# A decoder step on one core: the first modulation units of the channel mixer go in pairs between the thirds of the up projection

**Profiler page.** One profiled execution on the slowest core, in us unless ns is written; L12 is line 12 of the kernel. 1 busy time (PEld: TensorE's weight loads), 2 busy tenths in 40 slices (PEclk: granted clock), 3 DMA queues, 4 the chain that ended last, 5 costly groups with the idle time before them and its releaser, 6 DMA issues.

```text
span 2978.7 us, 43073 instructions
## 1 busy us (share of the span) xinstructions
PE 2814.6 (94%) x17000; PEld 2533.9 (85%) x17000; DVE 1491.7 (50%) x2119; ACT 570.4 (19%) x809; POOL 1539.6 (52%) x1638
## 2 busy tenths in 40 slices
PE   6999999989999999999878999998889999999997
PEld 4889989879999999998866666766659999999997
DVE  3533243464444444444965565655345454454446
ACT  3312121330000000001432323232221000000002
POOL 4443342455555555556644646454136665565655
PEclk9999999989999999999989999999889999999999
DMA  5351514222222222222000000002421111111112
GB/s 216 116 163 57 150 56 129 63 84 85 71 77 70 70 75 73 70 70 80 24 33 15 18 15 25 9 24 64 123 66 44 53 46 49 49 42 49 42 49 67
DMA packets 95771, 199.92 MB, mean 67 GB/s; under 512 B 25178, under 2 KB 55258, under 8 KB 94846
## 3 DMA queue, kind: packets, MB, share of 16 engines
q1 hardware_dynamic: 93042, 196.27, 20.7%
q10 hardware_dynamic: 2640, 2.44, 0.3%
HBM read 188.07 MB, written 10.61 MB: 67 GB/s over the span
## 4 chain that ended last, share of the span: by engine, by line
PE 86%; DVE 7%; SPq 2%; POOL 2%; ACT 1%; issue 1%; DMA 1%; DVEq 0%; POOLq 0%; ACTq 0%
PE ps L676 69%; PE ps L2122 4%; PE ps L2143 3%; PE ps L635 2%; PE ps L2095 1%; PE ps L2074 1%; PE ps L657 1%; SPq L2375 1%; DVE k_rest L2303 1%; DVE neg_max L2326 1%; SPq L2378 1%; SPq L2376 1%; PE ps L2040 1%; PE ps L1507 1%; PE ps L1517 1%
## 5 line engine op out<-in xcount | busy, mean ns | idle before, releaser
L584 POOL TENSOR_TENSOR w_hi<-w_raw,ones 128x256 fp32r<-128x256 f32 x684 | 517.1, 789 | 1060.3 <-PE ps L676 836.5
L589 POOL TENSOR_TENSOR w_lo<-w_raw,w_hi 128x256 fp32r<-128x256 f32 x684 | 629.8, 952 | 13.4
L676 PE MATMUL ps<-hn_head_f,w_hi 128*128 128x344 f32 x2112 | 458.0, 323 | 8.8 <-DVE x L999 4.6
L676 PE MATMUL ps<-hn_rest_f,w_hi 128*128 128x344 f32 x2112 | 454.7, 321 | 0.0
L676 PE MATMUL ps<-hn_head_f,w_lo 128*128 128x344 f32 x2112 | 452.6, 320 | 0.0
L676 PEld LDWEIGHTS ps<-hn_head_f,w_hi 128*128 128x128 f32 x2112 | 356.7, 189 | 20.7 <-issue 15.3
L676 PEld LDWEIGHTS ps<-hn_rest_f,w_hi 128*128 128x128 f32 x2112 | 359.2, 189 | 0.3 <-issue 0.2
L676 PEld LDWEIGHTS ps<-hn_head_f,w_lo 128*128 128x128 f32 x2112 | 354.5, 188 | 0.0
L732 DVE SCALAR_TENSOR_TENSOR x<-ps,mod,x 128x688 f32<-128x688 f32 x184 | 171.8, 934 | 267.2 <-PE ps L676 267.2
L676 PE MATMUL ps<-h_head,w_hi 128*128 128x344 f32 x1056 | 237.4, 323 | 3.2 <-DVE h_tmp L1176 3.2
L676 PE MATMUL ps<-h_rest,w_hi 128*128 128x344 f32 x1056 | 233.9, 320 | 0.0
(11 more groups left out here) (427 smaller groups left out, 4530.6 us busy)
## 6 DMA issues: line engine op xcount, KB each, us to landing
w_raw<-in_w_units SPq DMA_DIRECT2D x187, 512.0 KB, 3.5
ada_raw<-in_ada_units SPq DMA_DIRECT2D x96, 512.0 KB, 4.3
ada_raw_start<-in_ada_units SPq DMA_DIRECT2D x16, 512.0 KB, 15.0
x<-in_x SPq DMA_DIRECT2D x8, 516.0 KB, 6.4
row_bcast<-row_scratch SPq DMA_DIRECT2D x4, 1032.0 KB, 6.0
out_y<-y_tiles SPq DMA_DIRECT2D x6, 688.0 KB, 3.5
state_s<-in_state_C SPq DMA_DIRECT2D x4, 1024.0 KB, 8.2
out_C_sample<-state_s SPq DMA_DIRECT2D x4, 1024.0 KB, 10.2
```

The costliest lines, as they stand in the source:

```text
L584: ins = pool.tensor_tensor(hi[s][:, k:k + 2, :], raw[u % 2][:, k:k + 2, :], ones[:, :].unsqueeze(1).to_broadcast([P, 2, P]), ALU.mult)
L589: ins = pool.tensor_tensor(lo[s][:, k:k + 2, :], raw[u % 2][:, k:k + 2, :], hi[s][:, k:k + 2, :].bitcast(F32), ALU.subtract)
L676: mm = nc.tensor.matmul(out(c), w, v[:, a:b], start=(first and p_ == 0), stop=(last and p_ == 2))
```

**Timings so far.**

| what | value |
|---|---|
| median of three runs | 2984.69 us |
| the profiled execution's own time | 2980.71 us |
| its span in the profile | 2978.7 us |
| PE busy (share of the span) | 2814.6 us (94%) |
| DVE busy | 1491.7 us (50%) |
| ACT busy | 570.4 us (19%) |
| POOL busy | 1539.6 us (52%) |
| chain that ended last, share of PE | 86% |
| mean granted TensorE clock | 0.971 |

**Task.**

```python
def ada_mod(c, w, b, n):
    mod = jax.nn.silu(c) @ w + b
    return jnp.split(mod[:, None, :], n, axis=-1)
...
def conv_ffn(h, buf, w_up, w_conv, b_conv, w_down):
    a, gt = jnp.split(h @ w_up, 2, axis=-1)
    ext = jnp.concatenate([buf.astype(a.dtype), a], axis=1)
    conv = b_conv
    for j in range(CONV_W):
        conv = conv + ext[:, j:j + s] * w_conv[j]
    out = (jax.nn.silu(conv) * gt) @ w_down
...
        x = x + gt1 * mix
        hn = rms_norm(x, g_norm2[layer]) * (1 + sc2) + sh2
        f, buf = conv_ffn(hn, conv_bufs[layer], w_up[layer], ...)
        x = x + gt2 * f
```

**Modification.** A pair of modulation units is used behind each third of the up projection of U and U+1, in place of six units behind all three thirds; the last pair goes between the up projections of U+2 and U+3. SyncE asks for the weight units U+2 and U+3 each behind one of the first two modulation units, ahead of the convolution's weights and of the other six modulation units. VectorE copies the rows of both modulation groups between the two convolution tiles of the first round. The second layer's channel mixer has no modulation units, and its order stays.

```diff
-    def pe_up_two_thirds(q, u, T, xh, xl, B):
+    def pe_up_two_thirds(q, u, T, xh, xl, B, after=None):
...
                 if t == 0 and kt == KT - 1:
                     pe_third_sum(q, 2, B)
+            if after is not None:
+                after(t)
...
     def sp_ffn(U, ada, l, F):
-        def adas(u, i=0):
-            if ada is not None:
-                for k in range(4):
-                    load_ada(u + k, i, 4)
-
         if l:
             for k in range(2):
                 load_unit(U + k)
         if ada is not None:
-            adas(4 * ada)
-        if l:
+            for k in range(2):
+                load_ada(4 * ada + k)
+                load_unit(U + 2 + k)
+            nc.sync.wait_ge(third_x, 3 * KT)
+        else:
             fl(nc.sync, T_N3)
-        else:
-            nc.sync.wait_ge(third_x, 3 * KT)
         nc.sync.dma_start(F["cw"][:, :, :], t["conv_w"][l]).then_inc(conv_loaded, 16)
         nc.sync.dma_start(F["cb"][:, :, :, :], t["state_conv"][l]).then_inc(conv_loaded, 16)
-        for k in range(2, 4):
-            load_unit(U + k)
         if ada is not None:
-            adas(4 * (ada + 1))
+            for k in range(2, 8):
+                load_ada(4 * ada + k)
+        else:
+            for k in range(2, 4):
+                load_unit(U + k)
...
         if ada is not None:
-            pe_up_two_thirds(TAIL_M, U, T, hnh, hnl, F["tail"])
-            pe_ada_units(ada, range(4), 6, before=ada)
-            pe_ada_units(ada + 1, range(0, 2), 7)
+            def ada_parts(t):
+                if t == 0:
+                    pe_ada_units(ada, range(0, 2), 6, before=ada)
+                elif t == 1:
+                    pe_ada_units(ada, range(2, 4), 6)
+                else:
+                    pe_ada_units(ada + 1, range(0, 2), 7)
+
+            pe_up_two_thirds(TAIL_M, U, T, hnh, hnl, F["tail"], after=ada_parts)
         else:
             pe_up_two(U, T, hnh, hnl, 9 * n + 2)
-        for g in range(2):
-            pe_up(U + 2 + g, 0, 0, T + 2 + g, 0, hnh, hnl)
+        pe_up(U + 2, 0, 0, T + 2, 0, hnh, hnl)
         if ada is not None:
             pe_ada_units(ada + 1, range(2, 4), 7)
+        pe_up(U + 3, 0, 0, T + 3, 0, hnh, hnl)
...
             if ada is not None and first:
-                dve_ada_rows(ada, 6)
+                for g in range(2):
+                    dve_ada_rows(ada + g, 6 + g)
...
             if ada is not None and first:
-                dve_ada_rows(ada + 1, 7)
                 for g in range(2):
                     dve_ada(ada + g, 6 + g)
```

**Estimate beforehand.** TensorE was taken to bound the first channel mixer nearly everywhere, so its hole is paid in full. About 12.9 + 1.5 = 14.4 us go from 2984.7 us, a few tenths return: 2970.4 us, range 2967.0 to 2974.0.

**After the run.** New time over old: 0.9946, so faster.

The changed kernel takes 2970.2 us (median of five runs, 2966.63 to 2974.94); the kernel before took 2984.69 us in five runs beside it (2982.76 to 2988.33). The ratio is 0.9946, with an interval of 0.9929 to 0.9962, so 11 to 21 us went. The profiled execution took 2966.63 us with a span of 2964.6 us.

A forecast was written before the change was run, and what follows sets the result against it.

The forecast's parts named there:

- 14.4 us going: First channel mixer's start: about 12.9 us of TensorE waiting plus 1.5 us of slow clock were to go.
- a few tenths coming back: After the change TensorE may wait for the eviction of U's result from PSUM: a few tenths of a us return.
- The hole's 12.9 us of waiting: Between the thirds and U+2's projection: 16.09 us, with three pairs of 1.07 us, so about 12.9 us waiting, to go.
- The 1.5 us of clock behind the hole: Two up projections behind the hole take 24.37 us, the same 144 matmuls later 22.82: another 1.5 us to go.
- The 22.82 us of the forecast: Time of the same 144 matmuls later, set against 24.37 us for the two up projections behind the hole.
- The wait for the eviction of U's result: TensorE may now wait for U's result to leave PSUM, hidden in the hole so far: a few tenths return.
- U+3's split inside U+2's projection: U+3 can be split only after the thirds, in about 8 us, within the 11.4 us of U+2's projection.
- The cause of the hole: SyncE's load order: four modulation loads stretch over 45.58 us, U+2 is asked for only behind them; GpSimd idles 31.80 us.
- the way to a slower kernel: Late loads for pairs, U+2's split slowing normalisation, loop's first loads queueing: some 7 us each, 2991 us; slower chance 0.02.
- No later wait takes the gain back: The loop behind the stretch is bound by TensorE and moves forward as a whole, with no later wait seen.

**Why the prediction was right, and where its sum was off.**

**The main cause.** The hole of 16.1 us between the thirds of U's and U+1's projection and the projection of U+2 was made by two delays that lay over each other: the modulation units waited for their own loads into two buffers, and U+2 was loaded and split only behind them. The pairs between the thirds take away both: each pair's next loads land under 7.75 us of matmuls, and with the buffers used earlier the one queue of loads moves on to U+2 sooner (with the pairs, but the old order of loads, its first four modulation loads spread over 31.25 us in place of 45.58). The numbers: with the new order of the loads alone the ratio to before was 0.9992 (0.9975 to 1.0009) and 14.2 us were left between the thirds and U+2; with the pairs, but U+2 held back to about where it was asked for before, it was 0.9997 (0.9981 to 1.0014), and TensorE waited 9.4 us for U+2; with both delays gone 1.4 us are left and the ratio is 0.9946 (0.9929 to 0.9962).

**The time, right, in part by luck.** 2970.4 us was forecast within 2967.0 to 2974.0, and 2970.2 was measured, 14.5 us less than before. The forecast had 14.4 us going and a few tenths coming back. The stretch that the change touches, from the first matmul of the first third to the first matmul of the loop, became only 12.0 us shorter in the trace. The profiled runs also differ by 3.3 us in front of it, which the change did not make (below), and by 1.2 us the other way behind it. Against 24 other runs of the kernel before, with a median of 2982.51 us, the changed kernel's 2970.2 is 12.3 us less.

**The hole's 12.9 us of waiting, right in size, but not all of it was waiting.** The forecast took 1.07 us for each of the three pairs in the hole and called the rest waiting. The stretch between the thirds and U+2 went from 16.09 to 3.39 us with the same three pairs in it; these 12.7 us are already net of a new wait of 0.4. But TensorE's timeline of the kernel before (start, length, idle time in brackets), and its wait for U+2's split there (total, times, longest), show that only the first pair took 1.07 us:

```profile
640.43 1.05 PE L635 MATMUL ps<-ada_raw,silu_c 128*32 128x512 f32 x4 [3.47 <-DMA ada_raw<-in_ada_units]
641.73 1.92 PE L635 MATMUL ps<-ada_raw,silu_c 128*32 128x512 f32 x4 [0.24 <-DMA ada_raw<-in_ada_units]
647.61 3.15 PE L635 MATMUL ps<-ada_raw,silu_c 128*32 128x512 f32 x8 [3.96 <-DMA ada_raw<-in_ada_units]
```

```profile
PE ps L676 <- POOL w_lo L589: 1.3, 1, 1.3
```

The second and the third pair took 2.97 and 3.15 us, at a granted clock of 0.66 and 0.50 in their stretches. So about 9.0 us of the hole were waiting (7.7 for modulation loads, 1.3 for U+2's split), and some 4 us were pairs that ran slowly. In the changed kernel a pair takes 1.00 us, so both parts went. Why a pair at half clock took nearly three times as long, and not twice, no run shows.

**The 1.5 us of clock behind the hole, right, with a small cost against it.** The two up projections went from 24.37 to 23.17 us, 1.2 us; the granted clock in them is 1.00 now, and was 0.94 before. The 22.82 us of the forecast were for 144 matmuls in one piece. Now a pair of modulation units stands between the two projections, and the same 72 matmuls by themselves take 11.54 us in the loop as well, 23.08 for two; most of the missing 0.3 us is therefore this cut and not the clock.

**The wait for the eviction of U's result, right.** It was put at a few tenths and is 0.4 us.

**U+3's split inside U+2's projection, right.** It was put at about 8 us and took 8.1 (636.58 to 644.72 us), and TensorE has no wait for it.

**The cause of the hole, incomplete.** The prediction named the order of the loads, with U+2 asked for only behind four modulation loads. Putting U+2's load first, and nothing else, brought nothing that could be measured. And with the pairs between the thirds, SyncE's old order gave a stretch of 56.3 us and a ratio of 0.9960 (0.9943 to 0.9977), which cannot be told from the whole change. The pairs are the part that is needed; the early request of U+2 is not, and by the stretch it costs about a microsecond, because it puts U+2's split beside the normalisation.

**The cost of U+2's split beside the normalisation, left out of the sum.** It was named only as part of the way to a slower kernel. While GpSimd split U+2, VectorE's normalising operations took 1.03 us in place of 0.56 and TensorE waited 0.8 us for them, and lost some 0.5 us more in starting again. With the split held back until that work was nearly done, the first third fell from 12.66 to 11.35 us. This term is 1.3 us. Two smaller ones were not foreseen: the clock's later rise in the first third, 0.5 us, which differs from trace to trace, and 0.4 us in the second and third thirds, which take 15.5 us with the pairs between them and 15.1 to 15.2 without. Against them, turning the modulation rows took 0.3 us less; whether that comes from VectorE's moved copies was not tried alone.

**No later wait takes the gain back, right.** From the loop's first matmul to the end the traces of the six kernels (before, after, and the four experiments) have 2298.8 to 2301.3 us.

**What lies in front of the stretch was not the change.** The first third began between 604.5 and 614.4 us in the six traces, earlier in the three kernels that load U+2 early (604.5, 606.8, 609.3) than in the other three (610.0, 612.6, 614.4). But the start of one weight load near 550 us already differs by 4.7 us between the traces (546.87 to 551.53), and the way from there to the store of the state of the mixer's last head, before the first changed instruction is issued (586 us at the earliest), takes 26.8 to 33.0 us. From that store to the first third it is 30.0 to 31.5 us in all six, with no order by when U+2 is loaded. In the profiled pair of before and after the kernel after was 4.1 us ahead at that store (575.91 against 580.00 us), which is more than the 3.3 us it has at the first third.

**What to carry to other kernels.**

Before a wait is taken away, look for a second one lying under it: here taking away either of the two alone gave nothing, because the other was nearly as long, and the chain of waits follows only the one that ends last. One edit can remove both: here using the modulation units earlier, between long pieces of matmuls, hid their own loads and let the one queue of loads, which goes in program order, reach U+2 in time. Read the time of an operation inside a pause there, and not from a place where the engine is busy: the pairs took up to 3.15 us in the hole and 1.00 us outside. When a helper engine's work is moved to another place, look at what it slows there.

**What the runs showed of the hardware.**

**VectorE and GpSimd slow each other.** VectorE's operation with two SBUF inputs took 1.03 us beside GpSimd's split and 0.56 us alone, on the same shape. GpSimd paid as well: four operations of the first half of the split took 3.86 us there and 2.81 us where VectorE was idle (at 732.80 us in the kernel before). The Trainium skill, on the page SBUF — State Buffer, section Who interferes with whom, says that a VectorE instruction with two SBUF inputs contends with a GpSimd instruction that reads SBUF; the trace agrees with these numbers. It also says that TensorE and ScalarE never wait on anyone. For TensorE the trace agrees: beside the split its matmuls took 0.31 to 0.32 us at full clock, as they did after it (0.42 for the first behind a wait), and it was held only by the late data, 0.8 us.

**The clock rises at different places in the same code.** TensorE pauses 4.5 us before the first third, and starts it at half clock. The tables by stretch show the granted clock (the third number from the right), first for the kernel before, where the third begins at 610.01 us, then for the kernel after, where it begins at 606.75:

```profile
610.00:613.00 3.00, 2.99 (x9) 2.54 (x9) 3.00 (x4) 1.29 (x3) 2.13 (x2) 0.50 0.00 0
613.00:615.00 2.00, 2.00 (x11) 1.99 (x10) 2.00 (x6) 1.59 (x4) 0.00 (x0) 0.71 0.00 0
```

```profile
606.70:609.70 3.00, 2.95 (x9) 2.56 (x9) 3.00 (x4) 1.29 (x3) 2.79 (x3) 0.50 0.30 75
609.70:611.70 2.00, 2.00 (x8) 1.95 (x7) 2.00 (x3) 0.67 (x2) 2.00 (x3) 0.50 0.00 0
611.70:614.70 3.00, 3.00 (x20) 3.00 (x20) 3.00 (x4) 1.73 (x4) 2.92 (x4) 0.95 0.02 5
```

In the kernel before the clock went from 1.2 to 2.4 GHz within the second stretch: a mean of 0.71 over 2 us means 1.16 us at half clock, so it rose some 4.2 us after the first matmul. In the kernel after, 0.95 over 3 us means 0.3 us at half clock, so it was about 5.2 us there. In the kernel with the split held back it was 5.2 us as well (0.77 between 614 and 615 us, for a third that begins at 609.26), and by the same reckoning 5.6 and 6.0 us in the two other kernels without a split beside the first third, the pairs with the old order of loads (0.86 between 618 and 619 us, for a third that begins at 612.64) and the pairs with U+2 held back (0.83 between 620 and 621, for 614.37). The first third took 10.86, 11.35, 11.53 and 11.68 us in the four kernels without that split, in the order of these times. One microsecond more at half speed costs about half a microsecond, which is the 0.5 us between 10.86 us and 11.35 us.

**The run-to-run differences lie ahead of the change.** The six traces differ by 9.9 us in when the first third begins, and by 2.5 us in all that follows the stretch. Most of the 9.9 us arises between 550 us and the store of the last head's state (573.7 to 582.9 us). In the 50 us from 550 to 600 us the granted clock is 0.93, 0.93, 0.90, 0.86, 0.83 and 0.80 in these traces, and the way to that store takes 26.8, 26.8, 30.0, 29.9, 31.5 and 33.0 us in the same order. What lets the clock differ there was not tested.
